# One-hot rows of the first gates: 14 of 32 groups on GpSimd, staged in 16 bit

### What is the reference?

```python
def peer(h, wq, keys, u_tab, v_tab):
    ...
        best_s, best_pos = lax.top_k(cand_s, P_TOPK)
        idx = jnp.take_along_axis(cand_i, best_pos, axis=-1)
        gate = jax.nn.softmax(best_s, axis=-1)
        u = u_tab[idx]
        v = v_tab[idx]
        act = jax.nn.gelu(jnp.einsum('nd,nhkd->nhk', hblk, u))
        return jnp.einsum('nhk,nhkd->nd', (gate * act).astype(v.dtype), v)
```

### What was edited?

Of the 32 groups, 14 have their rows made by GpSimd, as eight compares of 128x128 into a 16-bit buffer of one group; ACT copies such a group into the 8-bit table. DVE makes 12 groups (19 before) and ACT 6 (13 before). The two 16-bit buffers lie in the table's last four groups, so DVE and ACT make those four only after the last copy, and GpSimd waits for the copy of two groups ago.

```diff
--- before.py
+++ after.py
@@ -1013,7 +1013,8 @@
     N0 = 128 - LEAD
     NG = 256 // GT
 
-    FIRST_ROWS = ["act" if q % 5 in (1, 3) else "dve" for q in range(NG)]
+    FIRST_ROWS = [("dve", "pool", "act" if q % 8 == 2 else "dve", "pool")[q % 4] if q < NG - 4 else ("dve", "act")[q % 2]
+                  for q in range(NG)]
 
     def peer(layer, gate_cols, next_mod, extra, pool_extra=None, act_extra=None):
 
@@ -1075,6 +1076,7 @@
             "best", "best_in", "g_hi", "g_lo")
         (u_hi, u_lo, v_hi, v_lo, up_d, gelu, c_d, c_hi, c_lo, down_d, y_d) = sg.here(
             "u_hi", "u_lo", "v_hi", "v_lo", "up_done", "gelu", "c_done", "c_hi", "c_lo", "down_done", "y_done")
+        rows_h, rows_pool = sg.here("rows_h", "rows_pool")
         (rows_dve, rows_act, cols_d, ones_d, cols_p, w_d, w_in, h_lo) = sg.here(
             "rows_dve", "rows_act", "cols_done", "ones_done", "cols_pool", "w_done", "w_in", "h_lo")
 
@@ -1331,6 +1333,8 @@
             return A8[:, q % NG * GT:(q % NG + 1) * GT, :]
 
         def act_rows(q):
+            if q >= NG - 4:
+                act.wait_ge(*rows_pool.at(FIRST_ROWS.count("pool")))
             for r in range(GT):
                 tok = q * GT + r
                 t = act.activation(A8[:, tok, :], iota_h, ACT.Abs, bias=i1T[:, tok:tok + 1], scale=-1.0, saturate=False)
@@ -1338,7 +1342,23 @@
             act.wait_ge(*a.now())
             act.activation(rows(q), rows(q), ACT.Relu, bias=1.0, scale=-1.0, saturate=False).then_inc(rows_act.up(), 1)
 
+        def pool_rows(q):
+            k = FIRST_ROWS[:q].count("pool")
+            if k >= 2:
+                pool.wait_ge(*rows_pool.at(k - 1))
+            for r in range(GT):
+                tok = q * GT + r
+                t = pool.tensor_scalar(R16[k % 2][:, r, :], iota_h, i1T[:, tok:tok + 1], None, ALU.is_equal)
+            t.then_inc(rows_h.up(), 1)
+
+        def act_rows_in(q):
+            k = FIRST_ROWS[:q].count("pool")
+            act.wait_ge(*rows_h.at(k + 1))
+            act.activation(rows(q), R16[k % 2], ACT.Copy, saturate=False).then_inc(rows_pool.up(), 1)
+
         def dve_rows(q):
+            if q >= NG - 4:
+                dve.wait_ge(*rows_pool.at(FIRST_ROWS.count("pool")))
             toks = slice(q * GT, (q + 1) * GT)
             dve.tensor_tensor(rows(q), iota.unsqueeze(1).to_broadcast([128, GT, 128]),
                               i1T[:, toks].unsqueeze(2).to_broadcast([128, GT, 128]), ALU.is_equal, saturate=False).then_inc(rows_dve.up(), 1)
@@ -1374,7 +1394,8 @@
             Am, Bm = rows(q), Bs[q % 4]
             if q < NG:
                 by = FIRST_ROWS[q]
-                pe.wait_ge(*(rows_act if by == "act" else rows_dve).at(FIRST_ROWS[:q + 1].count(by)))
+                made = {"act": rows_act, "dve": rows_dve, "pool": rows_pool}[by]
+                pe.wait_ge(*made.at(FIRST_ROWS[:q + 1].count(by)))
             pe.wait_ge(*cols_made(q))
             if q >= 2:
                 pe.wait_ge(*w_in.at(q - 1))
@@ -1483,6 +1504,8 @@
             for q in range(NG):
                 if FIRST_ROWS[q] == "act":
                     act_rows(q)
+                if FIRST_ROWS[q] == "pool":
+                    act_rows_in(q)
                 if q >= 3:
                     act_gates(q - 3)
                 for j in LEAD_AT[q]:
@@ -1557,7 +1580,11 @@
                    [(tb, nh) for tb in range(2) for nh in range(2)], mod=next_mod)
 
         def pool_experts():
+            pool.wait_ge(*sg["iota_16"].at(1))
             pool.wait_ge(*g_lo.at(1))
+            for q in range(NG):
+                if FIRST_ROWS[q] == "pool":
+                    pool_rows(q)
             pool_cols(NG)
             for s in range(128):
                 if pool_extra and s + 1 == pool_extra[0]:
@@ -1577,6 +1604,9 @@
 
 
         Wt, A8 = ar.get("Wt", 8192), ar.get("rows", 32768, "p (t m) -> p t m", dt=F8, t=256)
+
+        R16 = [A8[:, 256 - 4 * GT + 2 * GT * k:256 - 4 * GT + 2 * GT * (k + 1), :].rearrange("p t m -> p (t m)").bitcast(F16).rearrange(
+            "p (t m) -> p t m", t=GT) for k in range(2)]
         W4 = [Wt.rearrange("p (j g r) -> p j g r", j=PW, g=NG), Wt.rearrange("p (g j r) -> p j g r", j=PW, g=NG)]
         pe_experts()
         act_experts()
```

### Where does the old version spend its time?

How to read it: one execution, slowest core, us unless ns; L and a number is a source line. 1 busy time by engine, 2 the same in 40 slices (tenths; PEclk the granted TensorE clock), 3 DMA queues, 4 the chain that set the end, 5 groups by cost and what they waited for, 6 DMA issues and landing times.

```text
span 2857.2 us, 47483 instructions
## 1 busy us (share of the span) xinstructions
PE 2455.6 (86%) x18966; PEld 2203.0 (77%) x18966; DVE 1932.1 (68%) x3450; ACT 1292.7 (45%) x2183; POOL 522.2 (18%) x315
## 2 busy tenths in 40 slices
PE   0997878689999999987687799999999869767786
PEld 0994478689999999766587699999999659656685
DVE  7857388966666666554698866666666564566975
ACT  1234243855454545434436754554544344345313
POOL 1440035012112111000062011111111000012310
PEclk9997989989999999998899899999999989778898
DMA  7551234256666666542343366666666535132200
GB/s 277 197 195 78 88 119 133 90 177 213 216 221 218 212 216 212 198 165 101 133 148 103 114 215 215 211 211 218 219 212 223 173 119 191 47 106 96 89 1 15
DMA packets 64490, 456.03 MB, mean 160 GB/s; under 512 B 7152, under 2 KB 7280, under 8 KB 10768
## 3 DMA queue, kind: packets, MB, share of 16 engines
q1 hardware_dynamic: 60480, 438.40, 43.6%
q0 software_dynamic: 3792, 14.61, 1.5%
HBM read 451.93 MB, written 1.05 MB: 159 GB/s over the span
## 4 chain that ended last, share of the span: by engine, by line
PE 64%; DVE 19%; ACT 9%; issue 5%; POOL 1%; DMA 1%; PEldq 0%; POOLq 0%; DVEq 0%; PEld 0%; ACTq 0%
PE PS L290 64%; ACT HI L1406 2%; ACT rows L1336 2%; DVE route L1233 1%; DVE route L1230 1%; DVE route L1240 1%; DVE route L1226 1%; DVE Y L2135 1%; DVE Cl L1433 1%; DVE LO L529 1%; POOL LO L535 1%; DVE TMP L328 1%; DVE route L1236 1%; DVE Y L2137 1%; ACT HI L1090 1%
## 5 line engine op out<-in xcount | busy, mean ns | idle before, releaser
L290 PE MATMUL PS<-h_part,HI 128*128 128x256 f32 x4800 | 900.0, 288 | 56.1 <-DVE LO L529 33.4
L290 PEld LDWEIGHTS PS<-h_part,HI 128*128 128x128 f32 x4800 | 779.1, 196 | 77.5 <-issue 36.6
L290 PE MATMUL PS<-h_part,LO 128*128 128x256 f32 x2400 | 687.4, 286 | 0.0
L290 PEld LDWEIGHTS PS<-h_part,LO 128*128 128x128 f32 x2400 | 469.9, 196 | 0.0
L1362 POOL TENSOR_TENSOR TMP<-TMP,gT 128x512 f16<-128x512 f16 x192 | 228.2, 1189 | 1091.3 <-DVE TMP L1354 1091.3
L290 PE MATMUL PS<-HI,Ch 128*128 128x512 f32 x1024 | 340.6, 414 | 23.9 <-DVE Cl L1433 23.9
L1406 ACT CAST HI<-ring 128x1024 fp32r<-128x1024 f32 x256 | 267.9, 1047 | 196.3 <-PE PS L290 196.3
L1542 DVE TENSOR_TENSOR LO<-ring,HI 128x1024 fp32r<-128x1024 f32 x200 | 244.8, 1224 | 111.3 <-ACT HI L1406 106.7
L1530 DVE TENSOR_TENSOR LO<-ring,HI 128x1024 fp32r<-128x1024 f32 x200 | 244.9, 1225 | 108.8 <-ACT HI L1090 108.8
L290 PE MATMUL PS<-LO,Ch 128*128 128x512 f32 x1024 | 317.2, 391 | 0.0
L290 PE MATMUL PS<-HI,Cl 128*128 128x512 f32 x1024 | 316.7, 391 | 0.0
(11 more groups left out here) (362 smaller groups left out, 3884.8 us busy)
## 6 DMA issues: line engine op xcount, KB each, us to landing
ring<-w_uv SPq DMA_DIRECT2D x200, 1024.0 KB, 4.9
ring<-w_ada SPq DMA_DIRECT2D x48, 1024.0 KB, 6.2
ring<-w_up SPq DMA_DIRECT2D x28, 1024.0 KB, 4.8
ring<-w_down SPq DMA_DIRECT2D x28, 1024.0 KB, 4.9
ring<-w_ad SPq DMA_DIRECT2D x24, 1024.0 KB, 5.0
ring<-w_abin SPq DMA_DIRECT2D x16, 1024.0 KB, 4.8
ring<-w_wq SPq DMA_DIRECT2D x16, 1024.0 KB, 4.9
ring<-w_min SPq DMA_DIRECT2D x16, 1024.0 KB, 4.9
```

The costliest lines, as they stand in the source:

```text
L290: return pe.matmul(out, lhsT, rhs, start=start, stop=stop)
```

### What were the times without the change?

| | before |
|---|---|
| median of 3 runs | 2858.19 us |
| the profiled execution | 2858.51 us, span 2857.2 us |
| PE busy | 2455.6 us (86%) |
| DVE busy | 1932.1 us (68%) |
| ACT busy | 1292.7 us (45%) |
| POOL busy | 522.2 us (18%) |
| mean granted clock of TensorE | 0.938 |

### What was predicted before the run?

DVE was taken to bound the 75 us stretch where each layer's first gates are made: 58.6 + 22 + 6 us of waits gives 87 us, +12 per layer, +24 in all: 2882 us, range 2842 to 2922.

### Did it help?

The kernel now needs 2.2% more time.

The kernel became slower: median 2919.12 us (2918.12 to 2921.09, 4 runs) against 2858.61 us (2853.77 to 2860.67, 4 runs), a ratio of 1.0215 with the 95% interval 1.0197 to 1.0233. That is 60.5 us, 30 per layer.

A forecast was written before the change was run, and what follows sets the result against it.

The forecast's parts named there:

- take turns on operands in SBUF: First gates of each layer: DVE and GpSimd do not run side by side; a 1.22 us DVE instruction took 3.36 us.
- DVE and ACT save: First gates of each layer: fewer groups save DVE 8.5 us and ACT 9.7 us per layer.
- whose time the turns were added to: First gates of each layer: half of each GpSimd instruction shuts DVE out, adding 22 us to DVE's 58.6.
- fits by itself: GpSimd's 112 instructions per layer take 45 us, within the 75 us in which the first gates are made.
- its waiting in half a sentence: First gates of each layer: GpSimd with its two buffers gets in only between DVE instructions; no size given.
- GpSimd's price: Each 128x128 GpSimd instruction: 0.27 us, a quarter of a 128x512, plus a fixed part, estimated 0.4 us.
- The forecast's mechanism: First gates of each layer: DVE is shut out while GpSimd works on SBUF operands, 22 us per layer.
- The strongest way to the other side: Short 16-bit GpSimd input blocks DVE for next to nothing; 8.5 to 9.7 us won less coupling, 2846 us; faster 0.29.

### Why was the prediction right in direction and wrong in size?

- **That the kernel gets slower was right, and so was part of the reason.** The forecast said that GpSimd and DVE would take turns on operands in SBUF and that this would cost more than DVE and ACT save. They did take turns, but the time went to the other engine than forecast. The main cause of the 60.5 us: GpSimd's compares became the slowest chain of the stretch, and about two thirds of the loss is their waiting for DVE. With one of the two operands of DVE's one-hot instructions and gates moved to PSUM, and GpSimd's instructions as they are, the kernel took 2878.7 us instead of 2919.1, 40 us less, and 104 compares took 68.4 us instead of 89.6. The Trainium skill, SBUF — State Buffer, section "Who interferes with whom", states that a DVE instruction with two SBUF inputs contends with a GpSimd instruction that reads SBUF; this trace and that run agree.
- **The step that failed: whose time the turns were added to.** The forecast took DVE for the limit: 58.6 us of its own, plus 112 x 0.2 = 22 us shut out, plus 6 us of waits, 87 us per layer instead of 75, 24 us in all. In the trace DVE lost 3 us, not 22. The short GpSimd instructions did the waiting: a compare of 0.60 us took up to 1.89 us, and the 112 of a layer filled 94.2 us, 0.84 us each, while DVE was busy only 63.1 us of the 107.6. The forecast wrote GpSimd's 45 us down as "fits by itself" and named its waiting in half a sentence with no number.
- **The term that was mis-sized beside it: GpSimd's price.** A quarter of its 128x512 multiplication plus a fixed part was put at 0.4 us per compare; the median is 0.606 us, 68 us per layer and not 45. The first thirteen of GpSimd's fourteen groups, 104 x 0.606 = 63.0 us, and the 18.0 us that follow them (mostly ACT's last three groups) are 81 us without any waiting, over the 75.8 us of before; at 0.4 us they would have been 60. When most of the waiting was taken away by DVE's operands in PSUM, the stretch was still 86.4 us and the kernel 0.84% slower than before.
- **The forecast's mechanism shows with long GpSimd instructions; that its numbers meet there is luck.** With one 128x1024 subtraction per group in place of eight compares (which leaves out the compare), DVE's instructions went from 0.42 and 0.69 us to 0.84 and 0.89 us on average, DVE lost 23 us per layer (forecast: 22), its 82.9 us filled an 87.2 us stretch, and the kernel took 2878.7 us, near the 2882 that was forecast for the change. But those 23 us come from 14 instructions of 2.51 us, 35 us together, and the forecast's 22 from half of 112 short ones of 0.4 us. Who loses depends on the GpSimd instruction, and that was not asked. Whether its length alone decides is not shown: the subtraction also reads two 32-bit operands where the compare reads one of 16 bit, and with the same compare at twice the size GpSimd still waited 28 us and DVE lost 4.
- **The strongest way to the other side did not happen.** It gave 2846 us if GpSimd blocked next to nothing. With DVE's operands in PSUM and one GpSimd subtraction per group, where hardly any of that waiting is left, the kernel took 2847.6 us (0.31% faster than before). That kernel leaves out the compare and its GpSimd is busy 31 us of the stretch, so it bears out that the turns and GpSimd's price ate the gain, and not the 2846 itself.
- **What did not matter.** GpSimd's waits for its two buffers cost nothing in the kernel after, since its compares ran without a gap. With the buffers laid elsewhere, so that the last four groups need not wait for the last copy, the kernel took 2920.6 us. Not tried: fewer groups on GpSimd, and a compare with the same result that is cheaper by itself.

### What carries over to other kernels?

Before work goes to an idle engine, write down its own chain (count x price of that very instruction, from a row or a small run) and add the waiting to the engine that is likely to lose it: here many short GpSimd compares beside a busy DVE waited some 21 to 27 us per layer themselves, and few long subtractions made DVE wait 23 us. GpSimd was to fit with 45 of 75 us; its compares cost half as much again as estimated, and the waiting took them to 94. Where DVE and GpSimd must run side by side, having one of DVE's two operands in PSUM took most of the turns away here, for two copies of together about 1 us.

### What did the runs show of the hardware that was not expected?

- The turns are not even. A compare of 0.60 us was not let in between two DVE instructions that follow each other closely: one that began during the first stayed out through all of the second and took 1.88 us. Twelve more of the 112 compares of that layer took 1.85 to 1.89 us beside a 128x1024 of DVE. A DVE instruction that meets a running GpSimd instruction of 2.05 us waits it out (2.27 us instead of 0.69). The Trainium skill, SBUF — State Buffer, section "SBUF: two separate sides", calls the shared ports an exclusive lock that is held for the whole instruction and not a split bandwidth; these pairs agree.
- DVE paid nothing for reading one operand from PSUM: the 128x512 took 687 ns on average and the 128x256 415 ns, against 692 and 418 ns with both from SBUF before.
- A GpSimd compare of one 16-bit input with a scalar per partition costs 0.597 us for 128 elements and 0.917 us for 256 at the shortest, 2.5 ns per further element; DVE's compares of 128x1024 at 1219 ns and 128x256 at 418 ns make 1.04 ns (an estimate, as their output types differ). The Trainium skill, GPSIMD Engine Reference, section "4.1 Engine selection", has one-input operations at roughly line rate; here this compare costs 2.4 times as much per further element as DVE's two-operand instructions, and the measurement decides.
